# A two-block transformer on one core: two more weight slots for the last expert layer, and another order of the first weight chunks

## What was changed

In the second expert layer the weights rotate through eight slots: the six of the ring and two made of arena buffers, free after the last memory head (`mO3`) and after the last memory projection (`mo3`). The accumulators are opened by the first scatter of the first turn, which is written out ahead of a loop of three, and the eight matmuls with zeros are gone. The selection matrix `Pg` is built and announced ahead of the weighted one `Pw`. The sums of squares ahead of the last router are taken over 32 columns for all tokens, copied, and turned to columns by `row6`. At the start the order is kkaakaak, the first chunk is loaded ahead of the memory's columns, its quarters are split in turn with pieces of the memory, and its first product goes quarter by quarter; both sums of squares are taken in one bank after that product. The bias rows are copied after `in0_1`.

```diff
+RING2 = 8
...
-START = "kaakakak"
+START = "kkaakaak"
...
-JOBS = ["rel", "ms0"]
+JOBS = ["rel"]
 for _i, _x in enumerate(START):
     _n = START[:_i].count(_x)
     if _x == "a":
         JOBS += [f"ada{_n}"]
     else:
-        JOBS += [f"memkv{_n}_0"] + (["ms1"] if _n == 1 else []) + [f"memkv{_n}_1"] + (["rstdM"] if _n == 1 else [])
+        JOBS += [f"memkv{_n}_0"] + (["ms01"] if _n == 0 else []) + [f"memkv{_n}_1"] + (["sum01"] if _n == 0 else [])
+    JOBS += ["rstdM"] if START[:_i + 1] == "kkaa" else []
...
+        added = [buf(11, SLOT), buf(9, SLOT)]
+        ORDER2 = (0, 1, "first added", 2, 3, 4, 5, "second added")
+
+        def slot2(c):
+
+            j = ORDER2[c % RING2]
+            if j == "first added":
+                return added[0], load_x[0], 0
+            if j == "second added":
+                return added[1], load_x[1], 0
+            s = (NA + NB + j) % RING
+            return ring[:, s, :], load_b[s], sum(pieces(CHUNKS_B[m]) for m in range(len(CHUNKS_B)) if SLOT_B[m] % RING == s)
...
-            sp.dma_start(memT, a["mem_columns"].rearrange("p (k t) -> p k t", t=T)).then_inc(mem_in, 16)
             for n, spec in enumerate(CHUNKS_A):
                 if SLOT_A[n] >= RING:
                     sp.wait_ge(used_a, SLOT_A[n] - RING + 1)
                 load(ring[:, SLOT_A[n] % RING, :], spec, load_a[SLOT_A[n] % RING])
                 if n == 0:
+                    sp.dma_start(memT, a["mem_columns"].rearrange("p (k t) -> p k t", t=T)).then_inc(mem_in, 16)
                     sp.dma_start(xT, a["x_columns"].rearrange("p (k t) -> p k t", t=T)).then_inc(x_in, 16)
...
                 for c in range(24):
-                    s = (NA + NB + c) % RING
-                    sp.wait_ge(used_b, i * 24 + (NB + c - RING + 1))
+                    place, landed, _ = slot2(c)
+                    if c < RING2:
+                        if ORDER2[c] == "first added":
+                            evacuated(sp, "mO3")
+                        elif ORDER2[c] == "second added":
+                            full(sp, "mo3")
+                        else:
+                            sp.wait_ge(used_b, NB + ORDER2[c] - RING + 1)
+                    sp.wait_ge(used_b, i * 24 + (NB + c - RING2 + 1))
...
+            evacuated(pool, "in0_1")
             pool.dma_start(bias_dram, bias_table.unsqueeze(1).to_broadcast([HEADS, P, PAD])).then_inc(bias_rows_out, 16)
...
+            high(0, (0, 1))
             act.wait_ge(mem_in, 16)
-            for k in range(KT):
-                ins = A(PARTS["mem"][0][:, k, :], memT[:, k, :], ACT.Copy, scale=vcol("norm_memkv_g_2", k))
-                if k % 2:
-                    ins.then_inc(x_high, 1)
-            high(0)
+            for j in range(4):
+                for k in (2 * j, 2 * j + 1):
+                    ins = A(PARTS["mem"][0][:, k, :], memT[:, k, :], ACT.Copy, scale=vcol("norm_memkv_g_2", k))
+                ins.then_inc(x_high, 1)
+                if j < 2:
+                    high(0, (2 + j,))
             act.wait_ge(x_in, 16)
             for j in range(4):
                 A(sq[1][:, 2 * j:2 * j + 2, :], xT[:, 2 * j:2 * j + 2, :], ACT.Square).then_inc(x_squared, 1)
             copy_out("rel", bias_st[:, 0:T], full(act, "rel")[0:HEADS, 0:T])
             evacuated(act, "rel")
             act.sem_inc(bias_staged, 1)
+            high(1)
+            act.wait_ge(mean_ready, 2)
+            A(rstd01, rstd01, ACT.Ln).then_inc(act_step, 2)
+            act.wait_ge(act_step, 2)
+            A(rstd01, rstd01, ACT.Exp, scale=-0.5).then_inc(rstd_ready, 2)
...
+            low_part(0, (0, 1))
             dve.wait_ge(mem_in, 16)
-            for j in range(4):
-                squares(memT, sq[0], j)
             mem_hi, mem_lo = PARTS["mem"]
             for k in range(KT):
                 dve.wait_ge(x_high, k // 2 + 1)
@@ -1049,24 +1074,34 @@
                                              ALU.mult, ALU.subtract)
                 if k % 2:
                     ins.then_inc(x_low, 1)
-            low_part(0)
-            mean(0)
-
-            def mem_keys(g):
-
-                for j in range(2):
-                    nm = f"memkv{g}_{j}"
-                    m = 4 * g + 2 * j
-                    ps = full(dve, nm).rearrange("p (k t) -> p k t", t=T)
-                    frees(V.tensor_tensor(memK[:, m:m + 2, :], ps, rstd_of(0).unsqueeze(1).to_broadcast([P, 2, T]), ALU.mult), nm)
-                    if g == 1 and j == 0:
-                        mean(1)
-
-            dve.wait_ge(rstd_ready, 1)
-            mem_keys(0)
+                if k in (1, 3):
+                    low_part(0, (2 + k // 2,))
+            for j in range(4):
+                squares(memT, sq[0], j)
+            dve.wait_ge(csil_ready, 1)
+            for k in range(KT):
+                ins = V.tensor_scalar(cs32[:, k, :], ones[:, 0:32], csil[:, k:k + 1], None, ALU.mult)
+            ins.then_inc(cs32_ready, 1)
+            frees(V.tensor_copy(part01, full(dve, "ms01")), "ms01")
             low_part(1)
+            ps = full(dve, "sum01")
+            frees(V.tensor_scalar(rstd01, ps, 1.0 / (32 * D), EPS, ALU.mult, ALU.add), "sum01")
+            evacuated(dve, "sum01")
+            dve.sem_inc(mean_ready, 2)
...
-            V.memset(zeros, 0.0).then_inc(zeros_ready, 1)
 
             frees(V.tensor_copy(partial, full(dve, "logit2")[:, 0:T]), "logit2")
-            row_mean_of("ms6", 1)
+            frees(V.tensor_copy(partial6, full(dve, "ms6")[:, 0:T]), "ms6")
+            row_mean_of("row6", 1)
...
+                        ins = V.tensor_scalar(Pg[:, t, c], iota[:, 0:CAP2], items[:, 0, t, bass.ds(i * 4 + j, 1)], None, ALU.is_equal)
+                ins.then_inc(p2_ready, 1)
+                for t in range(TT):
+                    for j in range(4):
                         r = items[:, 0, t, bass.ds(i * 4 + j, 1)]
                         w = items[:, 1, t, bass.ds(i * 4 + j, 1)]
                         c = slice(CAP2 * j, CAP2 * (j + 1))
-                        V.tensor_scalar(Pg[:, t, c], iota[:, 0:CAP2], r, None, ALU.is_equal)
                         ins = V.tensor_scalar(Pw[:, t, c], iota[:, 0:CAP2], r, w, ALU.is_equal, ALU.mult)
-                ins.then_inc(p2_ready, 1)
+                ins.then_inc(pw2_ready, 1)
...
+            def column_sums(ps, c0, sqb, ready, ks=range(KT)):
+
+                for k in ks:
+                    r = 32 * (k % 4)
+                    if k % 2 == 0:
+                        pe.wait_ge(ready, k // 2 + 1)
+                    ins = mm(ps[r:r + 32, c0:c0 + T], ones[:, 0:32], sqb[:, k, :], start=(k < 4), stop=(k >= 4))
+                return ins
...
-                w = chunk_a(i)
+                w = chunk("a", i, whole=i > 0)
                 for j in range(2):
                     if g < 2:
-                        project(f"memkv{g}_{j}", w, ("mem", 0), 2 * j)
+                        project(f"memkv{g}_{j}", w, ("mem", 0), 2 * j, arriving=0 if i == 0 and j == 0 else None)
                     else:
                         project_rows(f"memkv{g}_{j}", w, ("mem", 0), j)
-                    if g == 1 and j == 0:
-                        mean_square(1, sq[1])
+                    if g == 0 and j == 0:
+                        ps = start("ms01")
+                        column_sums(ps, 0, sq[0], squares_ready)
+                        done(column_sums(ps, T, sq[1], x_squared), "ms01")
                     if g == 3 and j == 0:
                         columns(ADA_FIRST - 1)
+                if g == 0:
+                    evacuated(pe, "ms01")
+                    done(mm(start("sum01"), ones, part01, start=True, stop=True), "sum01")
...
-            row_sums(ps6, sq[0], mo_squares, range(6))
             second_logits(range(6))
+            column_sums(ps6, 0, sq[0], mo_squares, range(6))
             done(second_logits(range(6, KT)), "logit2")
-            done(row_sums(ps6, sq[0], mo_squares, range(6, KT)), "ms6")
-            rows_of_h("gN", lambda: logits("route2", "logit2", E2, C_SUM2))
+            done(column_sums(ps6, 0, sq[0], mo_squares, range(6, KT)), "ms6")
+
+            def second_route():
+
+                evacuated(pe, "ms6")
+                ps = start("row6")
+                for t in range(TT):
+                    ins = mm(ps[:, t:t + 1], partial6[:, t * P:(t + 1) * P], sel_col, start=True, stop=True)
+                done(ins, "row6")
+                logits("route2", "logit2", E2, C_SUM2)
+
+            rows_of_h("gN", second_route)
...
-            pe.wait_ge(zeros_ready, 1)
...
-                    ins = mm(acc(m), y_s[:, m * P:(m + 1) * P], wT, start=False, stop=False, skip_group_check=True)
+                    ins = mm(acc(m), y_s[:, m * P:(m + 1) * P], wT, start=(opens and m % 2 == 0), stop=False, skip_group_check=True)
...
-            for m in range(0, KT, 2):
-                mm(psum[:, m // 2, :], zeros, cst[:, 0:512], start=True, stop=False, skip_group_check=True)
...
```

(143 more changed lines are left out.)

10 lines of the change are left out of this document (3 added, 7 removed).

## The program it belongs to

```python
# first block
mod = silu(c) @ w_ada + b_ada                       # 1024 x 6144
h = modulate(rms_norm(x, norm1_g), shift1, scale1)
proj = h @ w_in                                     # 1024 x 5120: q, k, v of two attentions, gates
x = x + gate1 * ((sigmoid(g_sb) * (o_sb @ w_branch_sb) + sigmoid(g_mb) * (o_mb @ w_branch_mb)) @ w_out)
x = x + gate2 * moe_ffn(modulate(rms_norm(x, norm2_g), shift2, scale2))   # 64 experts of width 256, 8 per token
x = rms_norm(x, final_g)
# second block
u = rmsnorm(x, norm_mix_g) @ w_in                   # convolution branch and latent attention
x = x + (g_conv * y_conv + g_mla * y_mla) @ w_mix_out
kv = rmsnorm(mem, norm_memkv_g) @ w_mem_kv          # 1024 x 2048: keys and values of the memory
x = x + (softmax(q k') v) @ w_mem_out
h = rmsnorm(x, norm_moe_g)
gates, idx = top_k(softmax(h @ w_router).T, 32)     # each of 16 experts takes 32 tokens
x = x + scatter_add(idx, (silu(h[idx] @ w_gate) * (h[idx] @ w_up)) @ w_down * gates)  # width 1024
out = rmsnorm(x, norm_final_g)
```

## Baseline

| | before |
|---|---|
| median of 3 runs | 1721.1 us |
| profiled execution | 1716.69 us |
| its span | 1714.9 us |
| TensorE matmuls busy | 1374.2 us (80%) |
| VectorE, ScalarE busy | 582.4 us (34%), 440.7 us (26%) |
| bytes moved | 524.62 MB, mean 306 GB/s |
| mean granted TensorE clock | 0.911 |

### Its profile

The page is one execution under the profiler, slowest core; times in us unless marked ns, Lnnn a source line. Parts: engine busy times, 40 slices in busy tenths (PEclk is TensorE's granted clock), DMA queues, the critical chain, the costliest instruction groups (busy, mean ns, idle before and its releaser), DMA issues.

```text
span 1714.9 us, 23335 instructions
## 1 busy us (share of the span) xinstructions
PE 1374.2 (80%) x9178; PEld 876.6 (51%) x9178; DVE 582.4 (34%) x1280; ACT 440.7 (26%) x680; POOL 7.4 (0%) x14
## 2 busy tenths in 40 slices
PE   5999998889998777877779999998856665655665
PEld 4788888764534433432468888997511311212112
DVE  3433666453334223322274665653300100001001
ACT  4433786301111001111053345453200000000002
POOL 0000000000000000000000000000000000000000
PEclk9999999989999889988889999999886878888868
DMA  9777622829999999999944433443599999999995
GB/s 333 268 283 283 234 99 90 320 98 393 413 374 418 399 406 423 405 405 422 387 171 148 147 112 135 177 169 138 205 423 409 422 419 412 422 417 415 422 415 206
DMA packets 123014, 524.62 MB, mean 306 GB/s; under 512 B 9744, under 2 KB 12968, under 8 KB 81472
## 3 DMA queue, kind: packets, MB, share of 16 engines
q1 hardware_dynamic: 121344, 518.68, 76.1%
q0 software_dynamic: 1456, 4.51, 0.9%
q10 hardware_dynamic: 144, 0.44, 0.1%
HBM read 522.53 MB, written 2.63 MB: 306 GB/s over the span
## 4 chain that ended last, share of the span: by engine, by line
PE 55%; DMA 27%; SPq 11%; DVE 3%; issue 2%; ACT 1%; DVEq 0%; ACTq 0%; PEldq 0%
PE psum L1781 21%; DMA ring<-in_w_up_e_dram 11%; DMA ring<-in_w_exp_up_dram 10%; SPq L567 9%; PE psum L2094 9%; DMA ring<-in_w_exp_down_dram 4%; PE psum L2067 3%; PE psum L2139 3%; PE psum L1788 3%; PE psum L2454 2%; DMA ring<-in_w_mem_kv_dram 2%; PE psum L2057 1%; DVE ring_r L997 1%; PE psum L1853 1%; PE psum L1797 1%
## 5 line engine op out<-in xcount | busy, mean ns | idle before, releaser
L1781 PE MATMUL psum<-arena_r,ring_r 128*128 128x256 f32 x3360 | 415.6, 284 | 31.0 <-issue 8.9
L1781 PEld LDWEIGHTS psum<-arena_r,ring_r 128*128 128x128 f32 x3360 | 404.2, 191 | 43.6 <-issue 23.7
L2094 PE MATMUL psum<-ring,arena 128*32 128x512 f32 (+1 forms) x1152 | 188.4, 638 | 78.3 <-DMA ring<-in_w_up_e_dram 77.6
L2454 PE MATMUL psum<-ring,arena 128*32 128x512 f32 x1024 | 160.9, 767 | 90.0 <-DMA ring<-in_w_exp_up_dram 87.4
L997 DVE TENSOR_TENSOR ring_r<-ring,ring_r 128x1024 fp32r<-128x1024 f32 x156 | 181.8, 1220 | 136.7 <-ACT ring_r L647 135.5
L647 ACT ACTIVATE ring_r<-ring 128x1024 fp32r<-128x1024 f32 x156 | 153.2, 1049 | 78.7 <-DMA ring<-in_w_in_dram 35.2
L2094 PEld LDWEIGHTS psum<-ring,arena 128*32 128x32 f32 (+1 forms) x1152 | 56.9, 127 | 193.0 <-issue 186.7
L2472 PE MATMUL psum<-ring,arena 128*32 128x512 f32 x512 | 88.4, 825 | 69.3 <-DMA ring<-in_w_exp_down_dram 66.2
L2454 PEld LDWEIGHTS psum<-ring,arena 128*32 128x32 f32 x1024 | 32.5, 126 | 203.1 <-DMA ring<-in_w_exp_up_dram 138.6
L1724 DVE TENSOR_TENSOR arena<-arena,psum 128x256 f32<-128x256 f32 x16 | 6.7, 421 | 267.1 <-ACT arena L955 267.1
L1387 DVE COPY arena<-psum 128x384 f32<-128x384 f32 (+1 forms) x72 | 42.3, 587 | 152.7 <-PE psum L2067 150.8
(11 more groups left out here) (386 smaller groups left out, 1225.5 us busy)
## 6 DMA issues: line engine op xcount, KB each, us to landing
ring<-in_w_gate_e_dram SPq DMA_DIRECT2D x64, 1024.0 KB, 12.2
ring<-in_w_up_e_dram SPq DMA_DIRECT2D x64, 1024.0 KB, 14.3
ring<-in_w_down_e_dram SPq DMA_DIRECT2D x64, 1024.0 KB, 16.3
ring<-in_w_exp_gate_dram SPq DMA_DIRECT2D x64, 1024.0 KB, 23.4
ring<-in_w_exp_up_dram SPq DMA_DIRECT2D x64, 1024.0 KB, 25.5
ring<-in_w_exp_down_dram SPq DMA_DIRECT2D x128, 512.0 KB, 15.2
ring<-in_w_in_dram SPq DMA_DIRECT2D x20, 2048.0 KB, 8.4
ring<-in_w_ada_dram SPq DMA_DIRECT2D x12, 2048.0 KB, 12.3
```

The source lines that it names most:

```text
L1781: ins = product(lambda a_, b_, k, first, last: mm(ps[:, t * T:(t + 1) * T], a_[:, k, c], b_[:, k, :], start=first, stop=last), w, x, arriving)
L2094: ins = mm(psum[c, 5, :], xg1[:, k, P * j + width * b:P * j + width * (b + 1)], gate[e][:, :, k, :], start=(k == 0), stop=(k == KT - 1))
L2454: ins = mm(psum[32 * q:32 * q + 32, b, :], xg[:, kk, CAP2 * e:CAP2 * (e + 1)], w[:, q // 2, k, (q % 2) * 512:(q % 2 + 1) * 512], start=(kk ...
```

## Expected

The prediction took the last expert layer as bound by its weight stream and the start by TensorE's waits: 1721 - 14.5 - 12 = about 1694 us, a deeper queue perhaps adding a microsecond or two; expected 1693 us, between 1683 and 1705.

## Timing with the edit

The edit hardly moved the run time (-0.48%).

| | before | after |
|---|---|---|
| median | 1719.36 us (6 runs, 1717.12 to 1721.59) | 1711.16 us (6 runs) |
| ratio | | 0.9952, 95% interval 0.9938 to 0.9965 |
| profiled execution | 1716.69 us | 1711.48 us |
| its span | 1714.9 us | 1709.7 us |
| mean granted TensorE clock | 0.911 | 0.911 |

One execution of the changed kernel took 1871.43 us at a granted clock of 0.717 and is left out of the ratio. The kernel became 8.2 us (0.48%) faster, where 1693 us had been forecast. By the interval of the ratio the gain lies between 6 and 11 us.

A forecast was written before the change was run, and what follows sets the result against it.

The forecast's parts named there:

- costs little: Input stage: the bias copy, moved to a stage with idle DMA time, was claimed to add little; no size given.
- The strongest way to a slower kernel: Start gains nothing, bias copy holds up two input chunks 21.5 us each: 1750 us; chance of slower 0.02.
- The second expert layer: Last expert layer, bound by its weight stream: about 14.5 us less, all on the path.
- two more chunks loaded ahead: Last expert layer: with eight slots two more chunks land while DMA engines stood idle, 10.1 us less.
- the earlier first release: Last expert layer: first slot freed earlier, about 3 us from the gather and some 1.5 us from shorter sums.
- the zero matmuls: Last expert layer: they held the gather until 1229.5 us; selection matrix alone ready near 1226, about 3 us.
- the shorter route: Last expert layer: shorter sums of squares before the router, some 1.5 us.
- The start: Kernel start, where TensorE waits: first input chunk near 81 us instead of 93.35, 12 us earlier.
- The second memory chunk: Kernel start: loaded and split by about 32.5 us, when the first chunk is done, instead of waiting until 44.8 us.
- the wide sums of squares: Kernel start: removed from the stretch before the first input chunk, 3.5 us.
- one half-clock stretch: Kernel start: slow stretch of the first 48 products goes away, 8.48 to 5.7 us.
- The middle: Between start and last expert layer: tied to slot releases, shifts along with the earlier start; no size of its own.

## Looking back

### Why the prediction was wrong

**The main cause of the missed time is the late copy of the bias rows, which the prediction let pass as "costs little".** The changed kernel takes 1711.16 us; with nothing but the copy put back to its early place (issued at 27.3 us instead of 99.5) it takes 1702.04 us, inside the forecast range of 1683 to 1705 us. The kernel before (1720.14 us in that comparison) with nothing but the late copy takes 1731.12 us. So the late copy costs 8 to 9 us in the changed kernel and 11.0 us (8 to 17) alone; in both traces with it the stretch from the first to the sixth input chunk takes 9.5 us more. The views of the DMA engines from 98 to 134 us show how. With the early copy:

```profile
q1 hardware_dynamic: 4791, 9.67, 75.9%
q0 software_dynamic: 36, 0.09, 0.7%
...
ring<-in_w_in_dram SPq DMA_DIRECT2D x3, 2048.0 KB, 7.8
ring<-in_w_ada_dram SPq DMA_DIRECT2D x3, 2048.0 KB, 12.0
```

In the changed kernel, in the same 36 us:

```profile
q1 hardware_dynamic: 4432, 8.95, 70.8%
q0 software_dynamic: 976, 2.62, 22.2%
...
ring<-in_w_in_dram SPq DMA_DIRECT2D x3, 2048.0 KB, 15.6
ring<-in_w_ada_dram SPq DMA_DIRECT2D x3, 2048.0 KB, 23.0
bias_rows<-bias_table POOLq DMA_DIRECT2D x1, 1532.0 KB, 21.5
```

The columns are packets, MB and the share of 16 engines for the queues, and KB and median us to landing for the issues. The copy (1.5 MB) and the gather that follows it (1 MB, read back from the copied rows) come through GpSimd's queue onto the same 16 engines as SyncE's weight loads, and the median 2 MB load takes twice as long to land. From 104 to 116 us the copy moved 1.44 MB and the ring 2.26 MB, 310 GB/s together, where the ring alone moves about 400 GB/s (1.60 MB from 104 to 108 us in the kernel with the early copy).

The step that failed is the one that took idle time of the DMA engines for room and put no number to the copy. What counts is when the load that TensorE needs next lands, and how much slack it has. In the kernel before, the load of the fourth input chunk was issued at 119.12 us and landed 7.8 us later; it was split by 132.7 us, and its product began at 137.1. The slack was about 4.5 us. In the changed kernel the same load, issued at 112.36 us, took 19.8 us, 12.0 more, and TensorE stood idle for about the difference of the two, 7.39 us. The load in the kernel before:

```profile
119.12 0.37 SPq L484 DMA_DIRECT2D ring<-in_w_in_dram  x1
```

The split and the product in the changed kernel:

```profile
132.17 1.06 ACT ring_r L673
...
133.26 4.64 DVE ring_r L1027 x4
```

```profile
137.95 2.29 PE L1820 MATMUL psum<-arena_r,ring_r 128*128 128x256 f32 x9 [7.39 <-DVE ring_r L1027]
```

Then it ran these 96 products in 13.1 instead of 11.3 us, at a granted clock of 0.50 (the lower of its two levels, 1.2 instead of 2.4 GHz) from 136 to 140 us, right behind the idle stretch, and of 1.00 from 142 us on. Wait and slow products make 9.2 of the 9.5 us. A later 48 products took 7.3 instead of 5.8 us; but they did so too with only the second layer's part put into the kernel before, where the copy is early and no load is waited for, so this is not shown to come from the copy. With the gather held back the idle time is still 4.92 us and the kernel takes 1707.45 us: the copy does most of the harm, the gather behind it the rest.

The Trainium skill, page "DMA: Bandwidth & Descriptors", section "Queues, rings and completion order", says that each DMA engine takes turns between the queue rows that have work for it, packet by packet. The trace agrees in so far as 22.2% of the engines' time went to GpSimd's queue while SyncE's loads were under way and landed late; the turns themselves aren't in these rows, and the total rate fell besides. The Trainium skill, page "TensorE: Matmul & The Clock Gate", Part 1, says that "the default state is throttled, and activity releases the throttle". The trace agrees at 136 us, right behind the wait; but in the changed kernel the granted clock also fell to 0.50 from 187 to 189 us, behind 16 us in which TensorE had been busy for 15.5 us at 1.00, and no run says why.

**The strongest way to a slower kernel had the right cause and wrong sizes.** It took the copy's whole 21.5 us of landing time as the delay of each of two chunks (43 us) and left the start without a gain. Measured, the copy and the gather make one chunk 7.4 us late and cost 9.5 us with the slow products behind it, and the start does gain. The slack of 4.5 us could have been read from the kernel before. The 12.0 us by which the load landed later could not be had from bytes: an estimate from 1.5 MB at the ring's 400 GB/s gives 3.9 us, which the slack would have covered. How the 12.0 us divide between shared turns and the lower total rate stays open.

**The second expert layer came as forecast in its total.** Expected were 10.1 us for two more chunks loaded ahead and 4.5 us for the earlier first release, 14.6 in all. From the layer's first load to the end of the span it took 539.6 instead of 554.6 us, 15.0 less. With six slots and all else as changed it took 550.8 us and the kernel 1719.38, so the slots make 11.2 us of the 15.0 by the trace (8.2 us by the medians), and the rest, 3.8 us, is the earlier release (72.9 instead of 76.8 us after the layer's first load). In that part the sizes were a little off: without the zero matmuls the gather begins 4.0 us sooner behind the routing, but its slow first products give 2.0 us back, so that 2.1 us remain where about 3 were forecast, and the shorter route brings the other 1.7 where 1.5 were. The stream's pace stayed as it was, 5.07 us for 2 MB. Put alone into the kernel before, this part gave 1708.2 us against 1720.14.

**The start was mis-sized: 12 us expected, 6.8 measured at the first input chunk (86.59 instead of 93.35 us, and 5.7 against the 92.25 us of a second profile of the kernel before).** The forecast put that chunk at 81 us, 5.6 us too early. The second memory chunk is indeed ready when the first is done and runs at a granted clock of 1.00, but its product begins at 34.1 and not 32.5 us. The sum struck the wide sums of squares and had no term for the narrow ones that stand ahead of that product now (1.86 us for the sums and 0.86 us for their total). The larger part of the shortfall lies in the last two memory chunks. With the order kkaakaak the third and fourth w_ada chunks stand side by side ahead of the last memory chunk, whose load waits behind theirs. It landed only at 64.9 us, ScalarE's split of it and one evacuation came ahead of the copies of the two w_ada results, and TensorE stood idle for 2.15 us:

```profile
64.90 3.90 ACT L673 ACTIVATE ring_r<-ring 128x1024 fp32r<-128x1024 f32 x4 [7.23 <-DMA ring<-in_w_mem_kv_dram]
...
69.28 1.07 ACT L652 ACTIVATE arena<-psum 128x512 f32<-128x512 f32 x2
...
69.91 1.86 PE L1891 MATMUL psum<-constants,arena 128*128 128x1 f32 x8 [2.15 <-ACT arena L652]
...
71.63 8.14 PE L1827 MATMUL psum<-ring_r,arena_r 128*128 128x512 f32 x24
```

The two w_ada chunks took from 62.5 to 71.8 us (9.3), where the last two of the kernel before took 3.75 and 3.4 us, and the 24 products behind them 8.01 instead of 5.70 us, at a granted clock of 0.50 from 70 to 76 us. With the 1.6 us of the later begin that is 6.0 us, less 0.4 in the rest of the stretch. The prediction had struck one half-clock stretch from the sum and hadn't asked whether the new order makes another.

**The middle was right.** It was taken to shift along with the input stage. From the load of w_branch_sb to the first load of the second expert layer the first two traces differ by 5.6 us, but the kernel before, profiled again, took 947.95 us for that stretch and the changed kernel 947.8. So the first profile of the kernel before lies about 5 us low in the middle, and its medians of 1719.4 to 1721.8 us are a better base than that profiled execution of 1716.69.

The account in all, between the second profile of the kernel before and that of the changed kernel: 5.7 us won at the start, 9.6 lost from the first to the sixth input chunk, 1.5 lost in the later slow products, 0.2 won in the middle and 15.0 in the second expert layer, which makes 9.8 us. The spans are 1719.5 and 1709.7 us, 9.8 us apart. The medians differ by 8.2 us, with an interval of 6 to 11.

### What to carry to other kernels

A transfer on a second queue is priced by what it does to the landing time of the loads under way, and then by the slack of the one that TensorE needs next; that the engines stand idle for a fifth of a stage (a busy share of 0.80 from 98 to 134 us in the kernel before) says nothing when the ring releases its slots just in time. Look for the place where no load has a deadline, and move the copy there or leave it; no such place was tried here, and the early one has a price of its own, 2.0 us later at the first input chunk of the changed kernel. Where a stage is bound by one weight stream, slots that can be filled before the stage begins are worth about their bytes at the stream's pace (two slots at 5.06 us each, against 11.2 us in the trace and 8.2 us in the medians). And profile the kernel before twice before a difference of 5 us in an untouched stage is explained.

### What the runs showed of the hardware

- A GpSimd-queue copy from DRAM to DRAM of 1532 KB took 21.5 us to land, beside a ring of weight loads at 99.5 us as well as at 26.1 us in the kernel before. In the 36 us from 98 us on, with the copy and a gather of 1 MB behind it, SyncE's 2 MB input loads took twice as long to land (median 15.6 instead of 7.8 us), and SyncE's issue of the load at 114.61 us took 5.94 us, where every issue of that stage took 0.37 us in the kernel before.
- An idle stretch of TensorE of 7.4 us was followed by 96 products that took 1.8 us more, and one of 2.15 us by 24 products that took 2.3 us more, each with a granted clock of 0.50 for some us: what the slower clock costs can be a quarter of the wait or more than all of it.
- In the changed kernel the granted clock also fell to 0.50 at 187 us, behind a stretch in which TensorE was busy for 15.5 of 16 us. At this place 48 products took 7.3 to 7.4 us instead of 5.8 in four of the eight profiles, one of them of a kernel in which no load had been waited for ahead of it.
- Two profiles of the same program differed by 5.8 us in a stretch of 945 us and by less than 0.1 us in the DMA-bound stretch behind it (554.6 us both times); a third kernel with the same code there took 558.2 us.
